# Loading half of the expert weights from ScalarE's queue instead of SyncE's

## The chip, the cores and the metric

The kernel runs on one core of one Trainium2 chip. The metric is device time in microseconds (us): the median of several executions. The kernel before takes 1437.65 us (three runs, 1437.0 to 1441.97).

The engines are named as the profile names them: PE is TensorE (PEld its weight loads), DVE is VectorE, ACT is ScalarE, POOL is GpSimd, SP is SyncE. A "q" behind a name (SPq, ACTq, POOLq) is that engine's sequencer issuing a DMA or handling registers.

## The reference, cut to what matters

One decoder layer is run on 512 prompt rows and 8 sample rows. Three mixers (pooling, dilated attention, a convolution) are projected together, added to the input and normalized. Then comes the part that this change touches, a mixture of experts:

```
logits = xt @ router_w + router_b            # 520 rows, 32 experts
top_v, top_i = top_k(logits, 4); gates = softmax(top_v)
for every block of rows that chose expert e:
    hh = xblk @ e_w_in[e] + e_b_in[e]         # 1024 -> 2048, float32
    gate, up = split(hh, 2)                   # clamped at 7
    act = gate * sigmoid(1.702 * gate) * (up + 1)
    yb  = act @ e_w_out[e] + e_b_out[e]       # 1024 -> 1024, float32
y = sum over a row's 4 experts of yb * gate;  x = layer_norm(alpha * x + y)
```

Every expert is chosen by some row, so all 32 experts' weights are read once: 8 MB of `e_w_in` (the up projection) and 4 MB of `e_w_out` (the down projection) for each, 402.7 MB in all.

## The kernel before, in words

`first_block` computes mixers, projection, first normalization and routing; it ends some 390 us after the start. `moe_block` runs the experts and the last normalization, and is the rest.

The experts are worked off as jobs. A job is one expert with up to 5 groups of 32 rows; in this run there are 32 jobs, of 1 to 5 groups. In a group the array is cut into quarters of 32 columns, so that PE works on 32 rows at a time, and the weights are the moving operand: the time of a job on PE goes with its number of groups.

Weights come in units of 1 MB: 128 partitions by one run of 8,192 bytes each. An expert has 8 up units and 4 down units, and `ring` has 12 places, one for each of them. A place is filled again, for the next job, as soon as PE has used up what lies in it. `load_unit(eng, e, j)` (lines 264 to 267) issues the DMA for place `j` from the engine that is given; the places 0 to 7 are `e_in`, 8 to 11 are `e_out`, and `unit_in[j]` counts the landing.

PE goes through the jobs so (lines 1735 to 1755): up of job u, then down of job u-1, then up of job u+1, then down of job u, and so on. `up` (L1692) waits for a unit, multiplies it with all groups (L1702) and raises `up_done`; `down` (L1710) does the same on L1716 and raises `down_done`. Between the two, DVE clamps and multiplies, ACT computes the sigmoid (`sigmoid`, L1759), and DVE transposes the result into `hid` for the down projection.

ACT has a second task, `results` (L1764): when the down projection of a job is done it scales the rows by their gates into `y` (L1770) and raises `y_done`, after which POOL scatters them with an accumulating DMA into `acc_rows` (L1630). POOL also gathers the rows of later jobs (L1621). The gathers and scatters run on the software queue q0; SP's loads run on q1, and what ACT issues runs on q10.

The order of the weight loads is written out by hand in SP's program (lines 1576 to 1590). In its turn u, SP waits for each of the 8 up units of job u to be used up and then issues the same unit of job u+1; after that it waits for each of the 4 down units of job u-1 and issues the same unit of job u. This is the order in which PE frees the places, and the order in which PE will want them.

ACT's program (lines 1774 to 1783) in turn u is `sigmoid(u)`, then `results(u - 1)`. After the last job both SP and ACT load the sums back for the last normalization, which takes the final 30 us or so.

Of the kernel before, what the change touches and what calls it, by code (L numbers as in the profile page):

```python
# [31 lines left out]
KT = D // P  # L32
# [14 lines left out]
NE, TOPK = 32, 4  # L47
FF = 1024
FT = FF // P
# [1436 lines left out]
def moe_block(nc, o):  # L1486

    ring, lists, lists_in, more_lists_in, brow, drow, jobs, count, C, sem, load_unit, unit_in = (
        o[k] for k in "ring lists lists_in more_lists_in brow drow jobs count C sem load_unit unit_in".split())
# [4 lines left out]
    with ExitStack() as ctx:  # L1494
# [3 lines left out]
        def bsem(name):  # L1498
            return ctx.enter_context(nc.semaphore(name))
# [25 lines left out]
        down_done = bsem("down_done")  # L1525
# [27 lines left out]
        def rows(i):  # L1553
            return P if i < NT else NS

        def load_sums(eng, i):
            eng.dma_start(fin[0:rows(i), i], acc_dram[i * P:i * P + rows(i)]).then_inc(acc_in[i], 16)

        def job_count(eng):
            return eng.value_load(count[0:1, 0:1], min_val=NE, max_val=MAXJ)  # L1560
# [3 lines left out]
        @block.sync  # L1564
        def _(sp):
            def expert_of(b):
                return sp.value_load(jobs[0:1, 3, bass.ds(b, 1)], min_val=0, max_val=NE - 1)

            first = expert_of(1)
            for k in range(KT):  # L1570
                sp.wait_ge(up_done, k + 1)
                load_unit(sp, first, k)
            sp.dma_start(l2g[:, :], o["ln2_g"].partition_broadcast(P)).then_inc(ln2_in, 16)
            sp.dma_start(l2b[:, :], o["ln2_b"].partition_broadcast(P)).then_inc(ln2_in, 16)
            last = job_count(sp)
            with sp.Fori(1, MAXJ) as u:
                with sp.If(u + 1 < last):
                    e = expert_of(u + 1)
                    for k in range(KT):
                        sp.wait_ge(up_done, KT * u + k + 1)  # L1580
                        load_unit(sp, e, k)
                with sp.Else():
                    sp.nop()
                with sp.If(u < last):
                    e = expert_of(u)
                    for q in range(FT // 2):
                        sp.wait_ge(down_done, FT // 2 * u + q + 1)
                        load_unit(sp, e, KT + q)
                with sp.Else():
                    sp.nop()  # L1590
            sp.wait_ge(sums_done, 1)
            for i in (0, 2, 4):
                load_sums(sp, i)
            for i in range(NT + 1):
                sp.wait_ge(y_ready, i + 1)
                dst = o["y_prompt"][0, i * P:(i + 1) * P] if i < NT else o["y_sample"][:, 0]
                sp.dma_start(dst, fin[0:rows(i), i]).then_inc(y_out, 16)
            sp.wait_ge(y_out, 16 * (NT + 1))
# [158 lines left out]
        @block.scalar  # L1757
        def _(a):
            def sigmoid(u):  # L1759

                a.wait_ge(g_ready, u + 1)
                nc.scalar.activation(ss[:, :, :], gg[:, :, :], ACT.Sigmoid, scale=SW_ALPHA).then_inc(sig_done, 1)  # L1762

            def results(u):  # L1764

                a.wait_ge(y_free, u + 2)
                a.wait_ge(down_done, FT // 2 * u + FT)
                ring4 = gate4[:, :, :].rearrange("p q j -> p (q j)")
                for j in range(JG):
                    ins = nc.scalar.activation(y[:, bass.ds(u % 2, 1), j].rearrange("p o n -> p (o n)"), py[:, j], ACT.Copy,  # L1770
                                               scale=ring4[:, bass.ds((u % AHEAD) * JG + j, 1)])
                ins.then_inc(y_done, 1)

            a.sem_inc(y_done, 2)
            sigmoid(0)
            last = job_count(a)
            with a.Fori(1, MAXJ) as u:
                with a.If(u < last):
                    sigmoid(u)
                    results(u - 1)  # L1780
                with a.Else():
                    a.nop()
            results(last - 1)

            def ln2_root(i):
                a.wait_ge(var2, i + 1)
                nc.scalar.activation(mv2[0:rows(i), i, 3:4], mv2[0:rows(i), i, 1:2], ACT.Sqrt).then_inc(rstd2, 1)
            a.wait_ge(sums_done, 1)
            for i in (1, 3):
                load_sums(a, i)  # L1790
            for i in range(NT + 2):
                if i <= NT:
                    ln2_root(i)
                if i >= 1:
                    m = rows(i - 1)
                    a.wait_ge(shift2, i)
                    nc.scalar.activation(fin[0:m, i - 1], fin[0:m, i - 1], ACT.Identity, bias=mv2[0:m, i - 1, 4:5],
                                         scale=mv2[0:m, i - 1, 2:3]).then_inc(normed2, 1)
# [164 lines left out]
```

## Time and profile before

| What | Value |
|---|---|
| median of three runs | 1437.65 us |
| the profiled execution, its time | 1434.89 us |
| its span, from the first to the last instruction | 1432.8 us |
| mean granted TensorE clock | 0.936 |
| PE busy | 1227.2 us (86%) |
| DVE, ACT, POOL busy | 515.8 (36%), 179.5 (13%), 320.6 (22%) |
| bytes read from HBM | 448.28 MB |

How to read it: busy times are of one profiled execution, which lies 2.8 us under the median of the runs; 2.1 us of its time lie outside the span. A clock of 1.0 is 2.4 GHz and 0.5 is 1.2 GHz. The DMA line counts how busy the 16 DMA engines of the core are, whichever queue the work comes from. A wait in the profile is put down to whatever ended last.

### The profile page before, as it was taken

How to read it: one execution, taken by the hardware profiler on the slowest of the kernel's cores; microseconds unless marked ns; L12 is line 12 of the kernel's file. 1: busy time of each engine (PE TensorE's matmuls, PEld its weight loads, DVE VectorE, ACT ScalarE, POOL GpSimd, SP SyncE). 2: the span in 40 equal slices, each digit the busy share in tenths (PEclk: the TensorE clock that was granted, in tenths of full speed). 3: DMA queues.
4: the chain of work that ended last, by engine and by line, in shares of the span. 5: the costliest groups of instructions: out<-in, count | busy, mean ns of one | idle time of the engine just before them, and what ended most of it. 6: DMA issues, size and time to landing. Idle time of an engine off the chain costs nothing.

```text
span 1432.8 us, 33256 instructions
## 1 busy us (share of the span) xinstructions
PE 1227.2 (86%) x12422; PEld 551.9 (39%) x12423; DVE 515.8 (36%) x822; ACT 179.5 (13%) x352; POOL 320.6 (22%) x266
## 2 busy tenths in 40 slices
PE   6898898986369999999988998998999889997870
PEld 5786473344123333334324433343333323342220
DVE  1997613336442222222422223142222222414225
ACT  0003212222001000001100001011010000101112
POOL 7400011303312122113222131122113212130113
PEclk9999978996599999999999999999999999998985
DMA  9600722036299999999999999999999999999973
GB/s 344 187 3 24 295 65 90 0 147 235 81 409 416 417 406 408 410 400 399 414 412 414 411 407 414 412 411 402 421 415 402 409 416 410 385 403 420 409 285 120
DMA packets 86394, 463.12 MB, mean 323 GB/s; under 512 B 13492, under 2 KB 29593, under 8 KB 36061
## 3 DMA queue, kind: packets, MB, share of 16 engines
q1 hardware_dynamic: 67339, 437.11, 75.0%
q0 software_dynamic: 16672, 18.27, 5.8%
q10 hardware_dynamic: 2354, 7.35, 1.3%
q8 instruction: 17, 0.28, 0.1%
q14 instruction: 12, 0.10, 0.0%
HBM read 448.28 MB, written 19.48 MB: 326 GB/s over the span
## 4 chain that ended last, share of the span: by engine, by line
PE 49%; DMA 19%; issue 3%; DVE 2%; SPq 0%; POOLq 0%; DVEq 0%; POOL 0%; ACT 0%; ACTq 0%
PE pu L1702 31%; PE rest L1716 16%; DMA ring<-in_e_in 11%; DMA ring<-in_e_out 7%; PE pu L1696 1%; PE rest L1727 1%; DVE bn L1882 0%; DMA fin<-acc_rows 0%; DVE fin L1898 0%; DVE xgT L1822 0%; DVE mv L1892 0%; SPq L267 0%; DMA acc_rows<-y,idx 0%; PE rest L1721 0%; DMA xq<-x_rows,idx 0%
## 5 line engine op out<-in xcount | busy, mean ns | idle before, releaser
L1702 PE MATMUL pu<-ring,xgT 128*32 128x512 f32 x5248 | 591.7, 604 | 32.2 <-DMA ring<-in_e_in 31.2
L1702 PEld LDWEIGHTS pu<-ring,xgT 128*32 128x32 f32 x5248 | 168.8, 111 | 437.9 <-issue 424.9
L1716 PE MATMUL rest<-ring,hid 128*32 128x256 f32 x5248 | 295.8, 382 | 21.8 <-DMA ring<-in_e_out 14.2
L1630 POOL DMA_INDIRECT acc_rows<-y,idx x82 | 130.1, 1587 | 757.7 <-ACT y L1770 728.7
L1852 DVE TENSOR_SCALAR gg<-pu 128x1280 f32<-128x1280 f32 x32 | 47.7, 1492 | 605.1 <-PE pu L1702 605.1
L1716 PEld LDWEIGHTS rest<-ring,hid 128*32 128x32 f32 x5248 | 166.8, 110 | 140.5 <-issue 37.5
L1762 ACT ACTIVATE ss<-gg 128x1280 f32<-128x1280 f32 x32 | 40.7, 1271 | 668.3 <-DVE gg L1852 668.3
L819 PE MATMUL pair<-xt,ring 128*128 128x260 f32 x448 | 103.5, 395 | 18.4 <-DMA ring<-in_w_in 12.5
L819 PEld LDWEIGHTS pair<-xt,ring 128*128 128x128 f32 x448 | 88.0, 197 | 32.7 <-DMA ring<-in_w_in 12.2
L1621 POOL DMA_INDIRECT xq<-x_rows,idx x82 | 85.9, 1048 | 54.1 <-issue 43.9
L1770 ACT ACTIVATE y<-rest,gate 128x256 f32 x160 | 61.9, 479 | 255.5 <-PE rest L1716 255.5
L1130 DVE SCALAR_TENSOR_TENSOR conv<-conv,chan_sb 128x512 f32<-128x512 f32 x90 | 78.0, 867 | 3.1
L641 POOL TENSOR_SCALAR ring<-ring,negm 128x128 f32<-128x128 f32 (+3 forms) x24 | 26.9, 1124 | 197.9 <-DVE negm L1372 197.9
L1696 PE MATMUL pu<-brow,chosen 128*32 128x512 bf16 x328 | 25.9, 414 | 46.5 <-issue 23.3
L1822 DVE STREAM_TRANSPOSE xgT<-xq 128x1280 f32<-128x1280 f32 x33 | 49.7, 1506 | 4.6 <-DMA xq<-x_rows,idx 4.6
L1869 DVE STREAM_TRANSPOSE hid<-uu 128x1280 f32<-128x1280 f32 x32 | 48.2, 1505 | 0.0
L1864 DVE TENSOR_TENSOR uu<-uu,ss 128x1280 f32<-128x1280 f32 x32 | 47.7, 1492 | 1.1
L1862 DVE SCALAR_TENSOR_TENSOR uu<-uu,gg 128x1280 f32<-128x1280 f32 x32 | 47.5, 1485 | 0.0
L1854 DVE TENSOR_SCALAR uu<-pu 128x1280 f32<-128x1280 f32 x32 | 47.4, 1481 | 0.0
L1867 DVE CAST chosen_down<-cst 128x32 bf16 x32 | 5.8, 182 | 110.1 <-PE rest L1716 107.0
L945 PE MATMUL pair<-ring,mix 128*128 128x512 f32 x80 | 39.4, 644 | 4.7 <-DMA ring<-in_w_o 4.7
L631 POOL DMA_INDIRECT list_rows<-pairs,spots x20 | 19.2, 960 | 59.7 <-DVE spots L1343 54.5
(260 smaller groups left out, 636.6 us busy)
## 6 DMA issues: line engine op xcount, KB each, us to landing
ring<-in_e_in SPq DMA_DIRECT2D x256, 1024.0 KB, 23.1
ring<-in_e_out SPq DMA_DIRECT2D x128, 1024.0 KB, 25.1
ring<-in_w_in SPq DMA_DIRECT2D x3, 1536.0 KB, 23.7
ring<-in_w_o SPq DMA_DIRECT2D x2, 2048.0 KB, 9.8
ring<-in_w_in SPq DMA_DIRECT2D x6, 512.0 KB, 12.0
xt<-in_xT SPq DMA_DIRECT2D x2, 1040.0 KB, 11.4
conv<-in_x_prompt SPq DMA_DIRECT2D x1, 2048.0 KB, 13.2
x_rows<-conv ACTq DMA_DIRECT2D x4, 512.0 KB
```

The costliest lines, as they stand in the source:

```text
L819: mm = nc.tensor.matmul(b[:, h, 0:HALF], wtile[:, tiles_of(lo, lo + P).start, k], xt[:, k, h * HALF:(h + 1) * HALF], start=k == 0, stop=k ...
L1130: ch.mark(V.scalar_tensor_tensor(cy[:, i, 0:SEQ], u[:, i, t:t + SEQ], taps[:, i, t:t + 1], cy[:, i, 0:SEQ], ALU.mult, ALU.add))
L1621: nc.gpsimd.indirect_dma_start(out=xq[:, u % 2, j], out_offset=None, in_=x1_quarters, in_offset=bass.IndirectOffsetOnAxis(ap=idx4[:, u % A ...
L1630: nc.gpsimd.indirect_dma_start(out=acc_quarters, out_offset=bass.IndirectOffsetOnAxis(ap=idx4[:, u % AHEAD, j:j + 1], axis=0), in_=y[:, u ...
L1702: mm = nc.tensor.matmul(pu[quarter(c), j], xgT[:, j, k], w[:, :, c * QC:(c + 1) * QC], start=False, stop=k == KT - 1, skip_group_check=True)
L1716: mm = nc.tensor.matmul(py[quarter(c), j], hid[:, j, 2 * q + f], w[:, f, c * QC:(c + 1) * QC], start=False, stop=q == FT // 2 - 1 and f == ...
L1770: ins = nc.scalar.activation(y[:, bass.ds(u % 2, 1), j].rearrange("p o n -> p (o n)"), py[:, j], ACT.Copy, scale=ring4[:, bass.ds((u % AHE ...
L1822: V.transpose(xgT[:, :, :, :].rearrange("p j k s -> p (j k s)"), xq[:, half].rearrange("p j n -> p (j n)")).then_inc(turned, 1)
L1852: V.tensor_scalar(gg[:, :, :], pu[:, :, 0], SW_LIMIT, None, ALU.min).then_inc(g_ready, 1)
L1862: at.do(V.scalar_tensor_tensor(uu[:, :, :], uu[:, :, :], 1.0, gg[:, :, :], ALU.add, ALU.mult))
L1864: V.tensor_tensor(uu[:, :, :], uu[:, :, :], ss[:, :, :], ALU.mult).then_inc(h_ready, 1)
L1869: V.transpose(hid[:, :, :, :].rearrange("p j f s -> p (j f s)"), uu[:, :, :].rearrange("p j n -> p (j n)")).then_inc(hid_ready, 1)
```

## The change

In turn u, the issue of the four down units of job u goes from SP's program to ACT's, and with it from q1 to q10. The waits are the same (each unit after its place was used up by the down projection of job u-1). ACT does it after `sigmoid(u)` and ahead of `results(u - 1)`; it now also reads the number of the expert from `jobs`. SP keeps the up units. The very first down units (job 0) are still loaded by SP, in `first_block`. Places, sizes, bytes and all other waits stay as they are.

```diff
@@ block.sync, in the loop over u
                 with sp.Else():
                     sp.nop()
-                with sp.If(u < last):
-                    e = expert_of(u)
-                    for q in range(FT // 2):
-                        sp.wait_ge(down_done, FT // 2 * u + q + 1)
-                        load_unit(sp, e, KT + q)
-                with sp.Else():
-                    sp.nop()
             sp.wait_ge(sums_done, 1)
@@ block.scalar, in the loop over u
                 with a.If(u < last):
                     sigmoid(u)
+                    e = a.value_load(jobs[0:1, 3, bass.ds(u, 1)], min_val=0, max_val=NE - 1)
+                    for q in range(FT // 2):
+                        a.wait_ge(down_done, FT // 2 * u + q + 1)
+                        load_unit(a, e, KT + q)
                     results(u - 1)
```

## Rows read from the trace of the kernel before

**Rows 1.** The page: DMA in 40 slices, SP's queue; then DMA of 840 to 1349 us.
```profile
DMA  9600722036299999999999999999999999999973
...
q1 hardware_dynamic: 67339, 437.11, 75.0%
...
DMA packets 35490, 207.85 MB, mean 408 GB/s; under 512 B 5549, under 2 KB 10193, under 8 KB 11197
```

**Rows 2.** The page: issues of the weights, KB each, median us to landing.
```profile
ring<-in_e_in SPq DMA_DIRECT2D x256, 1024.0 KB, 23.1
ring<-in_e_out SPq DMA_DIRECT2D x128, 1024.0 KB, 25.1
```

**Rows 3.** Waits of PE: engine, line, awaited; us in total, times, longest.
```profile
PE pu L1702 <- DMA ring<-in_e_in: 31.2, 35, 1.5
...
PE rest L1716 <- DMA ring<-in_e_out: 14.2, 15, 2.1
```

**Rows 4.** Instructions of load_unit's line: ns min/median/max; then landing times.
```profile
L267 SPq DMA_DIRECT2D ring<-in_e_in x256: 328/333/4848, 297.5 to 1348.0; - x128
...
DMA to landing us min/median/max: 4.8/23.4/30.1
```

**Rows 5.** Timeline of PE in the tail: start, us; in brackets idle before.
```profile
1358.12 1.94 PE L1702 MATMUL pu<-ring,xgT 128*32 128x512 f32 x8 [0.54 <-DMA ring<-in_e_in]
1360.61 1.94 PE L1702 MATMUL pu<-ring,xgT 128*32 128x512 f32 x8 [0.56 <-DMA ring<-in_e_in]
```

**Rows 6.** DMA queues, 28 to 36 us: packets, MB, share.
```profile
q1 hardware_dynamic: 282, 3.07, 91.6%
q10 hardware_dynamic: 277, 0.28, 10.0%
```

**Rows 7.** Three stretches: busy times, clock, DMA share, GB/s.
```profile
28.00:36.00 8.00, 8.00 (x38) 6.95 (x37) 6.91 (x6) 0.14 (x1) 7.85 (x8) 1.00 1.03 421
470.00:478.00 8.00, 8.00 (x80) 2.47 (x76) 0.00 (x0) 0.00 (x0) 0.00 (x0) 1.00 1.02 424
500.00:508.00 8.00, 8.00 (x80) 2.41 (x76) 0.00 (x0) 0.00 (x0) 2.32 (x3) 1.00 1.06 370
```

**Rows 8.** The chain's last pieces, 1345 to 1400 us: start, us, what.
```profile
1348.02 25.27 DMA ring<-in_e_in
1373.29 0.29 issue
1373.58 1.81 PE pu L1702 x8
...
1376.28 10.61 PE rest L1716 x192
...
1387.04 6.59 DMA ring<-in_e_out
```

**Rows 9.** The chain earlier: two catch-ups, and the last of three five-group jobs.
```profile
865.88 24.87 DMA ring<-in_e_in
...
1154.86 27.26 DMA ring<-in_e_in
...
1197.42 34.33 PE pu L1702 x320
```

**Rows 10.** DMA issues, 616 to 626 us, then 1220 to 1240 us.
```profile
ring<-in_e_out SPq DMA_DIRECT2D x2, 1024.0 KB, 8.3
...
ring<-in_e_out SPq DMA_DIRECT2D x4, 1024.0 KB, 13.5
```

**Rows 11.** ACT issuing a DMA; waits for ACT's results (L1770), for gathers (L1822).
```profile
18.10 0.45 ACTq L651 DMA_DIRECT2D rw<-in_router_w  x1
...
  PE rest L1721: 2.4, 1
...
  DMA xq<-x_rows,idx: 4.6, 1
```

**Rows 12.** A stretch in which the clock fell; columns as in rows 7.
```profile
1280.00:1330.00 50.00, 39.03 (x462) 13.55 (x458) 18.11 (x20) 6.42 (x12) 6.50 (x6) 0.90 1.02 413
```

## The prediction

> **What bounds the kernel now.** I read the page's slices first. From slice 12 to slice 38 the DMA line stands at 9, 27 slices of 35.8 us without a hole, and over 509 us in the middle the core moved 408 GB/s on average; nearly all of it is SP's queue q1, 437 MB [rows 1]. Next the waits: PE waited for weights only 31.2 + 14.2 = 45 us in all, in 50 short waits [rows 3]. So DMA and PE are close to each other, with DMA ahead as the limit. The landing times say how deep its queue stands: a unit lands in 4.8 us when nothing is ahead of it, and in 23 to 25 us at the median [rows 2, 4]. Where PE has caught up with the loads, it starts a unit every 2.49 us, 1358.12 to 1360.61 [rows 5]; that is the time of one unit, 1.05 MB at 421 GB/s. So (23.1 - 4.8) / 2.49 = 7 of the 12 places are usually waiting in the queue, and the end comes when all units are through.
>
> The time is therefore lost or won in two ways: the DMA engines move more or fewer bytes a second, or they stand idle because no place is free.
>
> **The change part by part.** *Bytes and waits.* 31 jobs times 4 units move from q1 to q10. No byte is added.
>
> *SP is relieved.* Its issues take 333 ns, but up to 4.8 us where the queue is full [rows 4]. Four fewer a job let it issue the next up units sooner, but they only join the same backlog some 18 us long. I take 0; it can't lose.
>
> *ACT issues.* An issue on ACT took 0.45 us [rows 11], four a job and a register load. Of these only the last stands between the end of a down projection and `results`, so `y_done` comes some 0.5 us later. PE needs `y_done` only after the next up projection; one wait for it shows in the whole run, 2.4 us in the tail [rows 11], and there the last unit's landing comes later still [rows 8]. Cost 0; without that cover at most 31 x 0.5 = 15 us. The new waits hold nothing else up: behind them on ACT stands `results`, which waits for the last of the same four events.
>
> *The order of landing.* This is the part that costs. On one queue the units land in the order in which PE will want them. With two queues, how are they served? The start of the kernel shows it: from 28 to 36 us SP and ACT both had loads queued, and q1 moved 282 packets while q10 moved 277 [rows 6], one to one, though q1's were some ten times larger (3.07 against 0.28 MB). Up and down units both consist of 8,192-byte runs, so while both queues hold work each gets half. The four down units of job u, issued while PE works on the down projection of job u-1, then pass the up units of job u+1 that were issued before them. They land earlier, and the last of those up units 4 x 2.49 = 10 us later, though PE wants the up units first. Nothing is lost as long as some unit is queued. Two places remain.
>
> *The tail.* In the trace the last up unit landed at 1373.29; PE then ran its 1.81 us, and the down projection of the job before began at 1376.28, 2.99 us after the landing, and ran 10.61 us; the last down unit was issued as it ended, 1387.04, and landed 6.59 us later [rows 8]. Four of those down units were served after the last up unit. In the new order they are served before it, so the last up unit lands at 1373.29 + 10.0 = 1383.3, the last down unit is issued at 1383.3 + 2.99 + 10.61 + 0.15 = 1397.0, and lands after 4.8 us, because its queue is empty: 1401.8 against 1393.63. That is +8.2 us (with 6.59 us of landing +10.0; if the four land only half ahead, +3). Everything behind it follows unchanged.
>
> *The jobs of five groups.* There are three; PE spends 34.33 us on the up units of the last [rows 9], in which the DMA could load 34.33 / 2.49 = 14 units while PE frees 8. The queue drains. At the end of the last one a unit still took 13.5 us to land, of the first 8.3 us [rows 10]; over an empty queue's 4.8 us that leaves 8.7 and 3.5 us of work queued. In the new order there is less: where PE catches up with the loads ahead of such a job, as it did at 865.88 and 1154.86 [rows 9], four down units lie landed and unwanted, so four fewer, 10 us, are queued. The DMA then idles 10 - 8.7 = 1.3 us in each of the last two, and in the first 0 to 6.5 us; before that one PE was not held by loads, so I take 3. Sum 5.6, between 0 (the order is made good in time) and 3 x 10 = 30 (no backlog at all was left).
>
> *The clock.* Where PE waited for loads at 1280 to 1330 us, its granted clock was 0.90 on average, hence 10 us at 0.5 [rows 12]. In the new order PE gets an up unit every 5 us while both queues are busy, so it falls more often. Half speed costs only where PE is behind; I take 2 us, the bounds being 0 and 10.
>
> *Gathers and scatters* share the engines with one queue now and with two then, so they take longer; the only wait for a gather is 4.6 us at the start [rows 11]. I take 0, up to 5.
>
> *Sum:* 0 + 0 + 8.2 + 5.6 + 2 = 15.8 us. On the profiled execution, 1434.89 + 15.8 = 1450.7 us (span 1448.6); the median of the runs lies 2.76 us above that execution, so the forecast is 1437.65 + 15.8 = 1453 us. Its own range is +3 (tail alone and half) to +26, 1441 to 1464 us.
>
> **The rivals.** *No change.* The queues could be served by age, or the ring could make good every delay; then the same bytes end when they ended, 1437.65 us, or up to 1444 with a part of the tail. For it: the DMA line has no hole to be made larger except at five groups. Against it: the one-to-one packets of rows 6. The Trainium skill, "DMA: Bandwidth & Descriptors", section "Issuing engines are not separate DMA queues", says that transfers started from several engines run on the same 16 engines and interleave, and that only issue time is saved; by that sentence the result would be this rival, 1437.65 us, and its word "interleave" is what the forecast is made of.
>
> *Faster.* The place is the stretches in which gathers and scatters run: there the rate fell to 370 GB/s, against 424 without them [rows 7], and the mean is 408. If a second hardware queue filled what they leave open, raising the mean half way, to 416, the 967 us of loading (27 slices) would shrink by 2% or 19 us; against 15.8 us of loss that leaves -3, and at 424 GB/s (-36 us) -20: 1417 to 1434 us, 1426 in the middle. It decides from a mean of 415 GB/s on. Against it: with two hardware queues busy the rate was 421 GB/s, no more than with one [rows 7], and the engines' share was already 1.03.
>
> *Much slower.* The clock falls in most of the small jobs and PE becomes the limit: some 13 jobs of two groups with 1.5 us each, 20 us on top, 1473 us. For it: rows 12. Against it: a slow PE leaves the loads time to get ahead.
>
> **How the numbers follow.** I give the forecast 0.55, no change 0.23, faster 0.10, much slower 0.12. A difference of 0.5%, 7.2 us, is about what this measurement can tell from none. Faster than 1430.5: 0.09, from the faster rival; within: 0.24, from no change, the low end of the forecast and the rest of the faster rival; slower: 0.67. The range of 8 in 10 reaches from the upper part of no change to the much slower case: 1437 to 1472 us.
>
> **What would show it.** Right: q1 and q10 carry about 307 and 137 MB; down units land in 10 to 20 us and the later up units in about 30; PE's waits move from down units (14.2 us before) to up units (31.2 before); the gap between the last up unit's landing and the last down unit's landing grows while DMA stands idle for some 8 us there; the rate while loading stays 408 to 410 GB/s. Wrong: down units still land in 25 us (served by age), or a mean over 415 GB/s, or an ACT that PE waits for.

## The result, and the profile after

The changed kernel takes 1456.05 us (median of four runs, 1453.43 to 1457.89) against 1438.27 us (four runs) of the kernel before: a ratio of 1.0116, with a 95% interval of 1.0101 to 1.013, or 16.7 us by the ratio (17.8 us between the medians). Losses below go by the ratio where nothing else is said. It is slower, by about what was forecast (15.8 us, 1453 us).

The profiled execution of the changed kernel took 1457.89 us (span 1455.8), the slowest of its four; that of before, 1434.89 us, lay under all of its runs. So the two traces differ by 23 us, and not all of that is the change.

The page of the changed kernel, DMA slices, rates and queues:

```profile
DMA  9601722035399999999999999999999999899963
...
q1 hardware_dynamic: 49483, 307.08, 52.6%
q10 hardware_dynamic: 20210, 137.38, 22.8%
...
ring<-in_e_in SPq DMA_DIRECT2D x256, 1024.0 KB, 18.2
```

437 MB on one queue [rows 1] have become 307 and 137, and up units land in 18.2 us at the median instead of 23.1 [rows 2], since fewer units are queued. The waits of PE in the changed kernel (engine, line, awaited; us in total, times, longest):

```profile
PE pu L1695 <- DMA ring<-in_e_in: 53.6, 22, 4.3
...
PE rest L1714 <- ACT y L1763: 3.0, 1, 3.0
```

Against [rows 3]: the 14.2 us for down units are gone, and the 31.2 us for up units have become 53.6, in fewer and longer waits. PE has down units early and lacks up units. In the kernel before, PE waited 2.4 us for ACT's results, once [rows 11]; here it is 3.0 us. That the two queues share evenly shows in a stretch in which both hold units, the DMA queues of the changed kernel from 790 to 798 us (packets, MB, share):

```profile
q10 hardware_dynamic: 226, 1.72, 51.5%
q1 hardware_dynamic: 231, 1.65, 49.8%
```

Added up over all the times behind 440 us in which, by their issues and landings, both queues hold units, 464 us in all, it is 13,453 packets on q1 to 12,158 on q10.

Where was time lost? Six stretches that together cover 580 to 1350 us, first of the kernel before (length, busy times of PE, PEld, DVE, ACT, POOL; then clock, DMA share, GB/s):

```profile
580.00:660.00 80.00, 79.10 (x1030) 32.66 (x1026) 19.61 (x21) 6.41 (x12) 12.17 (x9) 1.00 1.01 408
660.00:900.00 240.00, 219.29 (x2700) 87.51 (x2696) 71.80 (x80) 25.65 (x48) 57.80 (x44) 1.00 1.03 409
900.00:980.00 80.00, 77.82 (x1022) 32.24 (x1014) 20.37 (x23) 8.36 (x17) 15.82 (x13) 1.00 1.02 413
980.00:1210.00 230.00, 207.74 (x2497) 75.00 (x2493) 63.39 (x70) 22.45 (x42) 54.91 (x42) 0.99 1.03 410
1210.00:1270.00 60.00, 58.14 (x794) 25.11 (x790) 18.12 (x20) 6.41 (x12) 4.98 (x4) 1.00 1.00 399
1270.00:1350.00 80.00, 68.97 (x761) 22.92 (x753) 20.22 (x22) 6.99 (x13) 17.60 (x13) 0.94 1.03 406
```

and of the changed kernel:

```profile
580.00:660.00 80.00, 79.10 (x981) 30.62 (x977) 25.25 (x28) 7.68 (x13) 12.15 (x9) 0.98 0.98 382
660.00:900.00 240.00, 219.35 (x2689) 91.53 (x2685) 65.29 (x73) 24.35 (x47) 57.78 (x44) 0.96 1.02 408
900.00:980.00 80.00, 76.18 (x945) 30.15 (x941) 25.57 (x28) 7.67 (x13) 14.11 (x11) 1.00 1.00 396
980.00:1210.00 230.00, 209.55 (x2545) 82.16 (x2541) 63.25 (x70) 22.42 (x42) 48.82 (x37) 0.96 1.02 412
1210.00:1270.00 60.00, 58.12 (x703) 21.22 (x695) 14.05 (x17) 6.41 (x12) 12.07 (x9) 1.00 0.94 355
1270.00:1350.00 80.00, 64.81 (x826) 26.10 (x818) 22.30 (x25) 6.40 (x12) 13.61 (x10) 0.87 1.03 412
```

The first, third and fifth stretch each hold one of the three five-group jobs; only there did the rate fall by more than 1 GB/s, from 408 to 382, from 413 to 396, from 399 to 355. That is 26 x 80 / 408 = 5.1 us, 17 x 80 / 413 = 3.3 us and 44 x 60 / 399 = 6.6 us of loading: 15 us. In the other three, with 550 us, the rates agree within 1.5%, though the clock was lower (0.96 and 0.87).

The chain of the changed kernel, two of its five-group jobs and the tail (start, us, what):

```profile
920.19 34.33 PE pu L1695 x320
...
1216.11 34.33 PE pu L1695 x320
...
1373.29 21.49 DMA ring<-in_e_in
1394.78 0.29 issue
1395.07 1.93 PE pu L1695 x8
...
1397.94 10.95 PE rest L1709 x144
1409.04 0.34 ACTq L267
...
1411.87 0.21 PE rest L1714 x3
...
1412.89 5.20 PE rest L1709 x64
```

The last of these jobs began 18.7 us later than before (1197.42 [rows 9]), and the last up unit landed 21.5 us later (1394.78 against 1373.29 [rows 8]). The last step of the chain is another one than before: not the landing of the last down unit, but ACT's results and then PE's product of 5.20 us. In the profile of before, PE's up units of job 2 began at 432.68; here they began at 435.95, before PE had come to any unit that ACT loaded, so 3.3 of the 23 us belong to this execution and not to the change.

### The profile page after: what moved, and what is told of

It reads as the page before. It is cut to its first block, busy times and chain, and to the rows that moved or that the text cites. A ratio compares the mean times of both kernels' runs of the same rounds, so it can differ in the third digit from the quotient of the medians.

```text
span 1455.8 us, 33185 instructions
## 1 busy us (share of the span) xinstructions
PE 1238.3 (85%) x12422; PEld 562.6 (39%) x12423; DVE 515.8 (35%) x822; ACT 179.4 (12%) x353; POOL 319.6 (22%) x266
## 4 chain that ended last, share of the span: by engine, by line
PE 48%; DMA 21%; issue 3%; DVE 2%; POOLq 0%; DVEq 0%; POOL 0%; ACT 0%; ACTq 0%; SPq 0%
PE pu L1695 31%; DMA ring<-in_e_in 20%; PE rest L1709 15%; PE pu L1689 1%; PE rest L1720 1%; DVE bn L1879 0%; DVE fin L1895 0%; DMA fin<-acc_rows 0%; DVE xgT L1819 0%; DVE mv L1889 0%; DMA acc_rows<-y,idx 0%; PE rest L1714 0%; DMA xq<-x_rows,idx 0%; POOLq L1494 0%; ACT y L1763 0%
## 5 line engine op out<-in xcount | busy, mean ns | idle before, releaser
L1695 PE MATMUL pu<-ring,xgT 128*32 128x512 f32 x5248 | 597.9, 611 | 54.4 <-DMA ring<-in_e_in 53.6
L1695 PEld LDWEIGHTS pu<-ring,xgT 128*32 128x32 f32 x5248 | 174.1, 112 | 455.6 <-issue 439.7
L1709 PEld LDWEIGHTS rest<-ring,hid 128*32 128x32 f32 x5248 | 171.4, 112 | 124.9 <-issue 20.2
L819 PE MATMUL pair<-xt,ring 128*128 128x260 f32 x448 | 103.2, 394 | 18.8 <-DMA ring<-in_w_in 12.5
## 6 DMA issues: line engine op xcount, KB each, us to landing
ring<-in_e_in SPq DMA_DIRECT2D x256, 1024.0 KB, 18.2
```

The lines of the kernel that those rows point to most:

```text
L819: mm = nc.tensor.matmul(b[:, h, 0:HALF], wtile[:, tiles_of(lo, lo + P).start, k], xt[:, k, h * HALF:(h + 1) * HALF], start=k == 0, stop=k ...
L1695: mm = nc.tensor.matmul(pu[quarter(c), j], xgT[:, j, k], w[:, :, c * QC:(c + 1) * QC], start=False, stop=k == KT - 1, skip_group_check=True)
L1709: mm = nc.tensor.matmul(py[quarter(c), j], hid[:, j, 2 * q + f], w[:, f, c * QC:(c + 1) * QC], start=False, stop=q == FT // 2 - 1 and f == ...
```

## The experiments

Four theories were told apart. *Order*: with two queues served evenly, down units pass the up units that PE wants first, places fill with what is not wanted yet, and the DMA stands idle where PE is slow (five-group jobs) and in the tail. *ACT*: the issues and waits on ACT cost. *Rate*: two busy hardware queues move fewer bytes a second. *Clock*, or *every job pays*: PE's late up units cost in every job.

**All on ACT (e1).** One queue again, but ACT's.

```diff
@@ block.sync, in the loop over u: both stretches taken out
-                    for k in range(KT):
-                        sp.wait_ge(up_done, KT * u + k + 1)
-                        load_unit(sp, e, k)
...
@@ block.scalar, in the loop over u: the down units as in the change, and ahead of the sigmoid
+                with a.If(u + 1 < last):
...
+                    for k in range(KT):
+                        a.wait_ge(up_done, KT * u + k + 1)
+                        load_unit(a, e, k)
```

> All twelve units of a job are issued by ACT on q10 (up units ahead of the sigmoid, down units behind it); SP issues only those of jobs 0 and the up units of job 1. Theory 'order' (one queue keeps the units in the order in which PE wants them, so nothing is lost): 1438 to 1443 us, most of the 18 us of the change gone. Rival 'ACT' (what costs is that ACT issues and waits): three times the issues on ACT, so at least the change's 1456 us, up to 1480. Rival 'rate' (two busy hardware queues move fewer bytes a second): 1438 us, as there is one queue again.

Measured: 1441.11 us, ratio 1.0015 (1.0004 to 1.0026), +2.2 us. With three times the issues on ACT, all but 2 us of the loss is gone. So it was not ACT's work that cost; 12 issues a job in the middle of ACT's program are nearly free here, which also bounds the four of the change. PE's waits in this kernel are again those of one queue:

```profile
PE pu L1689 <- DMA ring<-in_e_in: 35.0, 38, 1.8
PE rest L1703 <- DMA ring<-in_e_out: 9.2, 11, 2.1
```

**Even and odd (e2).** Two queues, but in the wanted order.

```diff
@@ block.sync
-                    for k in range(KT):
+                    for k in range(0, KT, 2):
...
-                    for q in range(FT // 2):
+                    for q in range(0, FT // 2, 2):
@@ block.scalar, up units ahead of the sigmoid, down units behind it
+                    for k in range(1, KT, 2):
...
+                    for q in range(1, FT // 2, 2):
```

> Two queues again, but the even up and down units stay with SP and the odd ones go to ACT, so that one-to-one service of the two queues gives nearly the wanted order. Theory 'order': 1438 to 1443 us. Rival 'rate': about the change's 1456 us, as two hardware queues are busy all the time. Rival 'ACT' (its issues and waits cost): six issues a job on ACT against the change's four, 1456 to 1465 us.

Measured: 1440.7 us, ratio 1.0011 (0.9999 to 1.0023), not told apart from no change. Two queues as such lose nothing, and win nothing: *rate* falls on both sides, the prediction's *faster* with it.

**Swap (e3).** Up units by ACT, down units by SP.

```diff
@@ block.sync, in the loop over u: the down units stay
-                    for k in range(KT):
-                        sp.wait_ge(up_done, KT * u + k + 1)
-                        load_unit(sp, e, k)
@@ block.scalar, ahead of the sigmoid
+                    for k in range(KT):
+                        a.wait_ge(up_done, KT * u + k + 1)
+                        load_unit(a, e, k)
```

> The other way round: up units issued by ACT on q10 ahead of the sigmoid, down units by SP on q1. The same four units pass the same eight. Theory 'order': 1452 to 1460 us, as the change. Rival 'ACT': the wait for the down units is gone from ACT, eight issues ahead of the sigmoid instead; if only what stands ahead of the results costs, 1438 us, if every issue costs, 1470 us.

Measured: 1454.4 us, ratio 1.0104 (1.0087 to 1.0121), +15 us, about the change's loss. Which engine issues which half does not matter; that the halves are on two queues does.

**Half (e4).** Two of the four down units on ACT.

```diff
@@ block.sync
-                    for q in range(FT // 2):
+                    for q in range(2, FT // 2):
@@ block.scalar
+                    for q in range(2):
```

> Only down units 0 and 1 of each job go to ACT, units 2 and 3 stay on SP. Theory 'order': two units (5 us of loading) instead of four are ahead of their turn; the queue that was left at the end of the last two five-group jobs (8.7 us) covers that, in the first (3.5 us) 1.5 us is lost, and in the tail 2 to 4: 1440 to 1446 us, less than half of the loss. Rival 'rate' or 'ACT' (in proportion to what is moved): half of the loss, 1447 us or more.

Measured: 1443.68 us, ratio 1.0026 (1.0016 to 1.0035), +3.7 us: about a quarter of the loss for half of the units, as a queue with a reserve behaves. The places were not the ones named, though. The stretches of this kernel that hold the three five-group jobs:

```profile
580.00:660.00 80.00, 79.10 (x1027) 32.47 (x1022) 21.85 (x25) 6.41 (x12) 12.17 (x9) 1.00 1.01 409
...
900.00:980.00 80.00, 77.18 (x1024) 36.13 (x1020) 25.57 (x28) 7.68 (x13) 14.13 (x11) 1.00 1.00 394
...
1210.00:1270.00 60.00, 58.57 (x756) 23.95 (x752) 16.52 (x18) 4.48 (x7) 9.24 (x8) 1.00 0.99 384
```

At the first job, where 1.5 us was expected to be lost, nothing was (409 GB/s). At the second, which was thought to be covered, the rate fell from 413 to 394. At the last, thought to be covered too, it was 384, against 399 before and 392 in e5 (below), whose loads are still in the old order there.

**The tail alone (e5)** and **all but the tail (e6).**

```diff
@@ e5: jobs 29 to 31 by ACT; around the issue of the down units
+                    with a.If(u > last - 4):
...
+                    with sp.If(u < last - 3):
@@ e6: jobs 29 to 31 by SP
+                    with a.If(u < last - 3):
...
+                    with sp.If(u > last - 4):
```

> The change for the last three jobs alone: the down units of jobs 29 to 31 are issued by ACT, all others by SP as before. Theory 'order, two places': this holds the tail term alone, 3 to 8 us, 1442 to 1447 us. Rival 'every job pays': 3 of 31 jobs, 2 us, 1441 us.

> The change for all but the last three jobs: ACT issues the down units up to job 28, SP those of jobs 29 to 31. Theory 'order, two places': the tail is as before, the three five-group jobs keep their loss, 11 to 15 us (13.3 us between the two traces), 1450 to 1454 us; in the trace the DMA share falls at the three five-group jobs and nowhere else. Rival 'the tail is most of it' (the prediction's 8.2 us): 1446 to 1448 us.

Measured: e5 1448.79 us, ratio 1.0073 (1.006 to 1.0087), +10.5 us, more than expected, for 3 of 31 jobs. e6 1450.51 us, ratio 1.0087 (1.0074 to 1.0101), +12.5 us, as expected. The three five-group stretches of e6:

```profile
580.00:660.00 80.00, 79.11 (x994) 31.06 (x990) 25.57 (x28) 7.68 (x13) 12.18 (x9) 0.98 0.97 384
...
900.00:980.00 80.00, 72.92 (x913) 30.16 (x907) 25.58 (x28) 7.68 (x13) 14.14 (x11) 1.00 0.99 390
...
1210.00:1270.00 60.00, 58.13 (x702) 21.52 (x698) 14.59 (x17) 6.41 (x12) 12.10 (x9) 1.00 0.93 358
```

The same three dips as in the change; in the stretches between and behind them the rate is 409, 412 and 412 GB/s. So both places exist, and *every job pays* falls. But 10.5 + 12.5 = 23.0 us, while both together cost 16.7: 6.3 us are counted twice (4 us if the medians are taken; each of the three intervals is some 2 us to either side). The DMA in the tail shows what differs. From 1376 to 1394 us, in 40 slices, the kernel before:

```profile
DMA  2322211019159898979999797999995879497943
```

then the tail alone (e5):

```profile
DMA  4332313131120101010000000000000000000097
```

and all but the tail (e6), whose last loads are issued in the same order as before:

```profile
DMA  9999999999999989899999999898989984977999
```

Before, and more so in e5, the 16 DMA engines are for some 4 and 9 us at most 3 and 4 tenths busy, while loads are still due: in e5 the last up unit landed at 1385.28 only. The landings show why. Each is counted in 16 steps (`then_inc(unit_in[j], 16)`, L267), and the trace holds the time of every step. The table has the time from the 8th to the 16th step of the last up unit, and what was moved from 1350 us to the end; its last column is the time beyond what these bytes take at 410 GB/s.

| Kernel | 8th to 16th step, us | from 1350 us to the end, us | MB | beyond 410 GB/s, us |
|---|---|---|---|---|
| before | 9.8 | 82.8 | 19.25 | 35.8 |
| the change | 9.8 | 105.8 | 26.29 | 41.7 |
| the tail alone (e5) | 17.3 | 96.8 | 20.38 | 47.1 |
| all but the tail (e6) | 2.6 | 94.7 | 25.87 | 31.6 |

So half of a unit's steps come long before the last one; taken as one step for each of the 16 engines, some engines run behind the others. In the kernel before, this lag grows from under 2 us at 450 us to some 10 us ahead of the tail. In e6, where the DMA stood idle at the five-group jobs, the lag went there: for the last up unit issued in each of the three it is 0.1, 0.3 and 0.1 us, against 1.7, 6.3 and 7.9 us before. With it went a part of the tail: behind 1350 us, e5 loses 11 us against the kernel before, the change 6, and e6 gains 4. The idle time at the five-group jobs let the late engines catch up and gave back some 4 to 5 us in the tail; that is the overlap, as far as one trace of each kernel can size it. Why some engines fall behind, no run here shows.

**At most three groups, before (e7) and changed (e8).**

```diff
 # in PE's each_group, both kernels
-                if j + 1 < JG:
+                if j + 1 < 3:
```

> The kernel before, but PE works on at most three groups of a job: groups four and five are left out of the up and down products, and what is read in their place is not computed. The longest job takes 31 instead of 52 us on PE, the loads are the same. Theory 'order': the loads alone set the end, a few us less than before, 1430 to 1438 us. It is the base for the next run.

> The changed kernel with the same cap of three groups (the same part of the products is left out). Theory 'order, two places': without five-group jobs the queue never runs empty before the tail, so 3 to 8 us over the run before it, against 18 us without the cap. Rivals 'clock' or 'every job pays': PE still gets its up units late in every job, so 12 us or more over the run before it.

Measured: 1438.97 us and 1447.26 us, 8.3 us apart (9.6 us by the two ratios, 1.0002 and 1.0069), where the kernels without the cap are 17.8 us apart (16.7 us by the ratio). That is a little over the 3 to 8 us of *order, two places* and under the 12 us of its rivals. (The base itself did not get shorter, as the loads set its end.) PE's waits in e7, and three of its stretches:

```profile
PE pu L1702 <- DMA ring<-in_e_in: 80.8, 85, 2.2
PE rest L1716 <- DMA ring<-in_e_out: 31.1, 39, 2.4
```

```profile
580.00:660.00 80.00, 70.34 (x854) 25.75 (x846) 19.80 (x23) 8.35 (x17) 19.31 (x14) 1.00 1.02 412
...
900.00:980.00 80.00, 67.25 (x824) 25.04 (x818) 24.47 (x29) 8.45 (x18) 16.17 (x13) 0.91 1.02 416
...
1210.00:1270.00 60.00, 50.05 (x586) 17.82 (x580) 18.12 (x20) 6.41 (x12) 8.91 (x7) 0.89 1.02 411
```

and in e8:

```profile
PE pu L1695 <- DMA ring<-in_e_in: 126.0, 47, 4.5
```

```profile
580.00:660.00 80.00, 70.21 (x921) 27.46 (x921) 27.17 (x30) 9.61 (x18) 12.16 (x9) 0.96 1.02 415
...
900.00:980.00 80.00, 65.26 (x849) 26.55 (x849) 26.04 (x30) 7.67 (x13) 14.11 (x11) 0.89 1.02 416
...
1210.00:1270.00 60.00, 47.97 (x570) 17.95 (x566) 17.06 (x19) 6.11 (x12) 12.08 (x9) 0.89 1.02 403
```

In e8 the three dips are gone: 415, 416, 403 GB/s. The clock is settled by e7: its PE waits 80.8 + 31.1 = 112 us for weights, against 45 us in the kernel before [rows 3], and its clock is down to 0.91 and 0.89 in two of the stretches, yet it takes the same time. A PE that waits does not cost here as long as the DMA has something to load. In the changed kernel PE is behind in the five-group jobs, and there its clock is 0.98 to 1.00. So *clock* falls for the middle of the kernel.

What is left between e7 and e8 is not the tail alone. From 1350 us to the end e7 takes 88.1 us for 19.21 MB and e8 95.4 us for 20.28 MB, 41.2 and 45.9 us beyond 410 GB/s: 4.7 of the 7.3 us between the two traces. The rest lies ahead, in small differences of the rate (403 against 411 GB/s in the last stretch shown), whose cause these traces do not show.

## Why the prediction was right, and where its working was not

The forecast came true in direction and size, and its mechanism, the order of landing at two places, is the one that the runs show. But that the sum of 15.8 us lies so near to 16.7 is partly luck: the term of the five-group jobs was too small by 7 to 9 us, and the overlap of the two places, which the sum left out, took 4 to 6 us back.

*What bounds.* Right. In the stretches without a five-group job the DMA moved 406 to 412 GB/s in both kernels.

*SP, ACT's issues, gathers: 0.* Right for the middle of the kernel. In the changed kernel an issue takes 0.34 us on ACT, and on SP none takes longer than 0.65 us any more, where one had taken up to 4.8 us [rows 4]; in the kernel before, 104 of SP's issues of weights took over 1 us, and all of them came with 9 or 10 units on their way:

```profile
L267 SPq DMA_DIRECT2D ring<-in_e_in x256: 314/333/654, 303.4 to 1373.3; - x128
...
L267 ACTq DMA_DIRECT2D ring<-in_e_out x124: 339/339/386, 421.0 to 1409.0; - x124
```

(load_unit's line, ns min/median/max). No gain from that shows in the time; and e1 with twelve issues a job on ACT, the slowest of 5.4 us, loses 2.2 us. In the tail one sentence missed: PE was said to find the results ready, as the last landing comes later. In the changed kernel PE waited 3.0 us for them, on the chain.

*The order of landing.* Right, and the core of it: 226 to 231 packets in the stretch shown, PE's waits moved from down to up units, and e2 and e3 show that order is what counts. The Trainium skill, "DMA: Bandwidth & Descriptors", section "Queues, rings and completion order", says that each DMA engine goes round the queues that hold work for it, packet by packet; the trace agrees with these numbers. The Trainium skill's sentence on interleaving (same page, section "Issuing engines are not separate DMA queues"), which was weighed as *no change*, is true of the rate (e2), but the order of landing is a cost beside it.

*The signs.* The two queues carry 307 and 137 MB, as was said, and the waits moved as was said. Down units land in some 9 to 17 us by their place among the four, up units in 16 to 27 (medians by place), where 10 to 20 and, for the later up units, about 30 were named. In the tail, from 1394 us on, the DMA's share was at most 2 tenths for 12 slices of 0.675 us, 8 us, as was said (1385 to 1412 us of the changed kernel, in 40 slices):

```profile
DMA  9999999996543210000000000749999999999999
```

One sign failed: the gap from the last up unit's landing to the last down unit's did not grow, it was 20.3 us before and some 19 us after. The prediction's own sum has it shrink, to 1401.8 - 1383.3 = 18.5 us; the sign contradicted the sum.

*The tail, 8.2 us.* Right in size: 10.5 us in e5, 4.7 us between the traces of e7 and e8, and in the change itself 6 us, as the late engines had caught up (table above). Its last lines were not right: after the last up unit's landing, 23.3 us passed until PE's last product ended (1394.78 to 1418.09), where 4.8 us for the last landing behind the down projection would have given 20.0. ACT's results stood in between (1409.04 to 1411.87), and PE's product then took 5.20 us, at a granted clock of 0.70.

*The five-group jobs, 5.6 us.* This is the term that was mis-sized. Measured: 15 us between the two traces (5.1, 3.3 and 6.6), and 12.5 us in e6, with a tail that is 4 us shorter. The step that failed is the reserve: 8.7 us of queued work at the end of the last such job, read from a landing time of 13.5 us [rows 10]. A landing time tells of the engine that is most behind. The last up unit that the kernel before issued in that job, at 1232.0, had 8 of its 16 steps after 4.8 us, the landing time of an empty queue [rows 4], and the 16th after 12.6 us. So half of the engines had already run dry in the kernel before, as the share in that job shows too:

```profile
1220.00:1230.00 10.00, 10.00 (x100) 3.05 (x96) 0.00 (x0) 0.00 (x0) 0.00 (x0) 1.00 0.94 368
```

With the share at 0.94 and 368 GB/s hardly any reserve was left to be counted, so 3.3 to 6.6 of the 10 us by which the queue got shorter became lost time at each of the three jobs. The right reading was the share, not the landing. The Trainium skill, same page, section "Why a DMA increments its semaphore by 16 and not by 1", says that the engines finish their parts of a transfer independently and only the full count means that all has landed; the 12.6 us from the issue to the 16th step, against 4.8 us to the 8th, agree.

*The clock, 2 us.* About right in size, but not where it was put. In the middle of the kernel it costs nothing that shows: e7 takes the time of the kernel before at clocks of 0.91 and 0.89. In the tail, PE's last 64 matmuls took 5.20 us at 0.70; at 1.00, 192 of them take 10.53 us (from 907.90 us in the changed kernel), so 64 take 3.5 us, and the clock cost 1.7 us there.

*The sum.* The terms were taken to add up. Measured, the five-group jobs (12.5) and the tail (10.5) overlap by 6.3 us, or 4 by the medians.

## What to carry to other kernels

When transfers bound a kernel and one queue already serves them in the order of use, as here, a second queue had no bandwidth to give and took the order away; split by turns (even and odd units) it did no harm, split by kind it did. The price was not in the waits of the consumer, which could grow unpunished, but in the moments when the queue runs dry: look there at the busy share of the DMA engines, and size the reserve by that share rather than by the time a transfer takes to land.

## What the runs showed of the hardware that was not expected

The DMA engines of the core drift apart under steady load: in the kernel before, the time from the 8th to the 16th step of a landing grows from under 2 us at 450 us to some 10 us at 1150, and they draw level where the queue runs dry (0.1 to 0.3 us at the five-group jobs of e6). In the tail of the kernel before, with loads still due, their mean share was at most 0.3 for some 4 us, and in e5 0.4 and less for 9 us ahead of the landing at 1385.28. And ACT takes three times the DMA issues beside its own work for 2.2 us in 1439.
